# Hybrid decoder layer on eight cores: dense weights rounded to bf16 from DRAM to DRAM, and the ring filled from the rounded copy in all four blocks

## What was changed

The cast into the ring and the write-out of the slot are gone. GpSimd's queue now casts each piece from `wy` straight to `wbf`, DRAM to DRAM, with two such transfers in flight: five after the sample state loads, fifteen after the sample constants, all ahead of the input loads of block 1, and the last six at the start of period 1. SyncE fills the ring from `wbf` in block 0 as well. The loads of pieces 0 and 1 now stand in SyncE's queue behind the sample state outputs.

```diff
-            for p in (0, 1, *range(YSLOTS, NY)):
-                sp_keep_y(e, p)
-            for n in range(NY, NBLK * NY):
-                ...
+            for n in (0, 1, *range(YSLOTS, NBLK * NY)):
+                sp_y_in(e, n)
...
-        def sp_keep_y(e, p):
+        def sp_y_in(e, n):
+            b, p = divmod(n, NY)
+            if n >= YSLOTS:
+                name, *key = y_done(*divmod(n - YSLOTS, NY))
+                e.wait_ge(*on(name, *key))
+            elif n >= YSLOTS - 2:
+                name, *key = x_done(0, n - YSLOTS + NX)
+                e.wait_ge(*on(name, *key))
+                e.wait_ge(*on(f"kept{n - YSLOTS + NX}"))
+            else:
+                e.wait_ge(*(on("states_pe.wk_q", 7) if p else on("states_pe.xa", 3)))
+            if b == 0:
+                e.wait_ge(*on(f"rounded{p % 2}", p))
             w = 3072 if p < 8 else 4096
-            e.wait_ge(*y_in(0, p))
-            e.dma_start(out=wbf[p, :, 0:w], in_=y_piece(0, p)[:, 0:w]).then_inc(*land(f"ykept{p % YSLOTS}", p))
+            e.dma_start(out=y_piece(b, p)[:, 0:w], in_=wbf[p, :, 0:w]).then_inc(*land(f"yring{n % YSLOTS}", b, p))
...
                 if b == 1:
-                    for p in range(YSLOTS, NY):
-                        pool_y_cast(e, p)
+                    for p in range(20, NY):
+                        pool_round(e, p)
...
-                    pool_y_cast(e, 2)
-                    pool_y_cast(e, 3)
+                    for p in range(5):
+                        pool_round(e, p)
                     after_hgrn(e, GR[SAMPLE])
                     e.dma_start(out=RB[SAMPLE].csts, in_=csts_d).then_inc(*land("csts_r"))
-                    pool_y_cast(e, 0)
+                    for p in range(5, 20):
+                        pool_round(e, p)
                 if b + 1 < NBLK:
                     pool_norm_in(e, GR[b + 1])
-                if b == 0:
-                    pool_y_cast(e, 1)
...
-        def pool_y_cast(e, p):
-            ...
+        def pool_round(e, p):
+            if p >= 2:
+                e.wait_ge(*on(f"rounded{p % 2}", p - 2))
             w = 3072 if p < 8 else 4096
-            e.dma_start(out=y_piece(0, p)[:, 0:w], in_=wy[p, :, 0:w]).then_inc(*land(f"ycast{p % YSLOTS}", 0, p))
+            e.dma_start(out=wbf[p, :, 0:w], in_=wy[p, :, 0:w]).then_inc(*land(f"rounded{p % 2}", p))
```

More of the change, by code:

```diff
@@ L561, in y_in @@
             b = min(b, NBLK - 1)
-            return on(f"{'yring' if b else 'ycast'}{(b * NY + p) % YSLOTS}", b, p)
+            return on(f"yring{(b * NY + p) % YSLOTS}", b, p)
         def x_piece(b, p, n=512):
@@ L606, in sp @@
             for p in (2, 3):
-                sp_keep_y(e, p)
+                sp_y_in(e, p)
             e.wait_ge(*on("states_act.G_tm"))
```

## What the kernel has to compute

```python
h = _rmsnorm(x, norm_mix_g)
u = h @ w_in                    # 1024 -> [HGRN2 | RWKV-7 | 2 x 1024 gates]
o_a, s_a_new = _hgrn2_branch(u_a, ...)
o_b, s_b_new = _rwkv7_branch(u_b, ...)
x = x + (sigmoid(u_ga) * (o_a @ w_a_out) + sigmoid(u_gb) * (o_b @ w_b_out)) @ w_out
h2 = _rmsnorm(x, norm_mlp_g)
x = x + square(relu(h2 @ w_up)) @ w_down         # d_ff = 4096
y = _rmsnorm(x, norm_final_g)
# x_prompt (8, 2048, 1024), x_sample (128, 4, 1024), all float32; one layer
```

## Baseline

| | |
|---|---|
| median of 3 runs (lowest to highest) | 1609.2 us (1607.64 to 1628.67) |
| the profiled execution: its time, its span | 1601.22 us, 1599.7 us |
| granted clock of the eight cores, in that execution | 0.897 to 0.907 |
| PE busy, DVE, ACT | 1357.5 us (85%), 843.1 us (53%), 761.3 us (48%) |
| casts of dense pieces of 1024 KB, issue to landing | 18, median 10.8 us |
| write-outs of them to `wbf` | 18, median 7.1 us |
| ring loads of 1024 KB from `wbf` | 54, median 4.9 us |
| GpSimd's queue (q0) | 60.66 MB, 19.4% of 16 engines' span |

### Its profile

The page is one execution under the profiler, slowest core; times in us unless marked ns, Lnnn a source line. Parts: engine busy times, 40 slices in busy tenths (PEclk is TensorE's granted clock), DMA queues, the critical chain, the costliest instruction groups (busy, mean ns, idle before and its releaser), DMA issues.

```text
span 1599.7 us, 32905 instructions; the slowest of 8 cores (1574.1 to 1599.7 us)
## 1 busy us (share of the span) xinstructions
PE 1357.5 (85%) x13094; PEld 701.6 (44%) x13094; DVE 843.1 (53%) x1513; ACT 761.3 (48%) x1404; POOL 52.4 (3%) x96
## 2 busy tenths in 40 slices
PE   3785577669879987899989989899899899988996
PEld 1332356424334444544444455444444554444452
DVE  2358855464185844445376645472867453644232
ACT  3675255343376434355576343574773444423021
POOL 1000000000000000010000000000000000100000
PEclk9886555679999998899989999999999999998998
DMA  9994960369965776256423231364222221652241
GB/s 208 176 253 77 179 184 24 78 163 203 231 183 158 181 172 168 64 174 221 145 72 118 101 107 55 138 223 137 84 96 102 81 81 41 212 173 93 81 158 59
DMA packets 69796, 218.19 MB, mean 136 GB/s; under 512 B 29136, under 2 KB 37712, under 8 KB 53136
## 3 DMA queue, kind: packets, MB, share of 16 engines
q1 hardware_dynamic: 45088, 128.16, 23.7%
q0 software_dynamic: 20528, 60.66, 19.4%
q10 hardware_dynamic: 4032, 27.26, 5.0%
HBM read 204.25 MB, written 48.47 MB: 158 GB/s over the span
## 4 chain that ended last, share of the span: by engine, by line
PE 71%; DVE 10%; ACT 9%; issue 6%; DMA 3%; SPq 0%; ACTq 0%; DVEq 0%; POOL 0%; POOLq 0%
PE ps L1255 15%; PE ps L1239 15%; PE ps L1163 7%; PE ps L783 5%; PE ps L893 5%; PE ps L1206 3%; PE ps L1217 2%; PE ps L990 2%; PE ps L966 1%; DVE sb_arx L1795 1%; PE ps L978 1%; PE ps L984 1%; DMA sb_xring<-wbfx 1%; DMA sb_yring<-wbf 1%; ACT sb_arx L1450 1%
## 5 line engine op out<-in xcount | busy, mean ns | idle before, releaser
L1239 PE MATMUL ps<-sb_hT,sb_yring 128*128 128x512 bf16 x1024 | 243.8, 386 | 0.9 <-ACT sb_hT L1585 0.9
L1255 PE MATMUL ps<-sb_yring,sb_ary 128*128 128x512 bf16 x1024 | 242.4, 388 | 0.9 <-DVE sb_arx L1795 0.7
L1591 ACT ACTIVATE sb_ary<-ps 128x512 f32<-128x512 f32 x128 | 75.8, 596 | 161.9 <-PE ps L1239 148.3
L1255 PEld LDWEIGHTS ps<-sb_yring,sb_ary 128*128 128x128 bf16 x1024 | 96.3, 99 | 119.6 <-issue 18.5
L1934 DVE TENSOR_TENSOR sb_ary<-sb_ary 128x512 bf16<-128x512 f32 x128 | 87.2, 690 | 115.9 <-ACT sb_ary L1591 115.3
L1239 PEld LDWEIGHTS ps<-sb_hT,sb_yring 128*128 128x128 bf16 x1024 | 95.0, 99 | 114.5 <-issue 15.8
L1163 PE MATMUL ps<-sb_hT,sb_yring 128*128 128x512 bf16 x512 | 122.9, 386 | 8.5 <-DMA sb_yring<-wbf 6.1
L1795 DVE TENSOR_TENSOR sb_arx<-ps,sb_arx 128x512 bf16<-128x512 f32 x80 | 55.3, 691 | 91.6 <-PE ps L990 91.1
L1908 DVE SCALAR_TENSOR_TENSOR sb_ary<-sb_ary,ps 128x512 f32<-128x512 f32 x64 | 43.5, 686 | 104.3 <-PE ps L1206 104.3
L1945 DVE TENSOR_TENSOR sb_ary<-sb_ary,ps 128x512 f32<-128x512 f32 x64 | 43.8, 687 | 103.5 <-PE ps L1255 103.5
L1450 ACT CAST sb_arx<-ps 128x512 bf16<-128x512 f32 x80 | 46.8, 585 | 108.0 <-PE ps L978 107.1
(11 more groups left out here) (406 smaller groups left out, 2369.4 us busy)
## 6 DMA issues: line engine op xcount, KB each, us to landing
sb_yring<-wbf SPq DMA_DIRECT2D x54, 1024.0 KB, 4.9
sb_xring<-wbfx ACTq DMA_DIRECT2D x24, 1024.0 KB, 5.4
sb_yring<-wy POOLq DMA_DIRECT2D x18, 1024.0 KB, 10.8
wbf<-sb_yring SPq DMA_DIRECT2D x18, 1024.0 KB, 7.1
sb_yring<-wbf SPq DMA_DIRECT2D x24, 768.0 KB, 6.9
sb_ary<-xp POOLq DMA_DIRECT2D x16, 512.0 KB, 7.0
y_p<-sb_ary POOLq DMA_DIRECT2D x16, 512.0 KB, 4.3
sb_yring<-wy POOLq DMA_DIRECT2D x8, 768.0 KB, 10.5
```

What stands on the lines that cost most here:

```text
L1239: m = e.matmul(p, wu[:, k, (fb % 4) * 128:(fb % 4 + 1) * 128], h[:, k, 0:n], start=k == 0, stop=k == 7)
L1255: m = e.matmul(p, M.aT[:, k, i * 128:i * 128 + r], wd[k // 8][:, k % 8, :], start=k == 0, stop=k == 15)
L1591: e.activation(M.rl[s % 2][:, 0:n], pst[next(bank)][:, 0:n], AF.Relu)._wait_ge(*on("up_mm", b, s)).then_inc(*inc("rl", b, s))
```

## Timing with the edit

Slower: a run takes 8.9% more time than it did.

| | before | with the change |
|---|---|---|
| median (lowest to highest) | 1608.42 us (1605.98 to 1637.48, 6 runs) | 1754.34 us (1747.29 to 1908.92, 6 runs) |
| ratio, 95% interval | | 1.0894 (1.0867 to 1.0922) |
| span of the profiled execution | 1599.7 us | 1752.5 us |

The kernel is 9% slower (the interval leaves out executions in which one die ran at a lower clock). The two spans are 152.8 us apart, and GpSimd's issues show where: its loads of block 0's residual, which mark the start of period 1, are issued at 480.4 us instead of 358.3, 122.1 us later; from there to the input loads of block 2 it takes 360.9 us instead of 335.0. The rest is about 5 us. These are the slowest cores, 6 before and 3 with the change. By the medians of the eight cores the start is 119.9 us later, and the stretch to block 2's inputs takes 355.8 us instead of 332.0.

What follows compares the result with a forecast made beforehand. It took TensorE to bound period 1, with the ring ahead of the matmuls. From 1609.2 us it took 8 us given back and added 3 us for slower small loads: 1604 us, 1587 to 1626 eight times in ten.

Steps and rivals of the forecast that it cites:

- What bounds period 1, and what the change gives back there: Period 1: TensorE bounds it, the ring kept ahead of the matmuls; 6.4 us and perhaps some issue time return, 8 us together.
- The price of the roundings beside the small transfers: Period 0 with twenty casts: slower small decay loads and first two ring loads cost 3 us; DMA free 77 us from 200 to 320.
- Which small transfers were on the path: Period 0: the sample group's small decay loads and the first two ring loads get slower, 3 us put on that.
- The rate: Period 0, GpSimd's queue: 6.0 us per MB, so fifteen pieces (14.25 MB) take 86 us, the last issued near 315 us.
- The rival that was named: DRAM to DRAM at 9 us per MB, fifteen pieces 128 us, inputs and decay loads 30 us late, 1635 us; no own chance.

## Review

### Why the prediction was wrong

The forecast was 1604 us, no change; measured were 1754.3 us, 146 us more than before. A rounding is here one transfer that reads a dense piece in float32 from DRAM and writes it to DRAM in bf16. Period 0 is the stretch with the recurrent branches of block 0 and of the sample group, period 1 the one with block 1's branches and block 0's dense part. The main cause: the twenty roundings of period 0 keep all DMA engines full from 170 to 380 us, and the small transfers of the sample group's state, which form a chain in which each waits for the one before, hardly get through beside them. With the twenty left out the kernel took 1630.4 us, so they cost 124 us.

- **What bounds period 1, and what the change gives back there.** It said that the ring was ahead of the matmuls and that 8 us would come back, 6.4 of them a wait for a branch weight. That something comes back is shown, the size and the place are not. With the last six roundings moved out of the way, period 1 took 329.5 us by the median of the eight cores, before the change 332.0, which is within the spread of the cores, and a branch-weight wait of 14.3 us stood in it. With the roundings in strips of 1024 elements it took 317.9 us, and every core (314.8 to 321.8) was quicker than any before the change (325.4 to 335.1). The granted clock of period 1 was higher too on the slowest core, 0.96 and 0.95 in these two runs against 0.93, so that not all of it need be the lighter traffic. A small slip beside it: between the waits of 6.4 and 4.6 us that were named as the longest stands one of 4.7 us for VectorE.
- **The price of the roundings beside the small transfers.** This is the step that failed. It put 3 us on slower small transfers and first ring loads. In place of 3 us stood some 150: three waits in period 0 of 24.3 us (state outputs), 19.4 us (a branch weight) and 79.8 us (a state load), and 26 us near 520 us, where the first ring loads waited behind the six roundings at the start of period 1 (by the medians of the eight cores the period took 355.8 us, and 329.5 us in the run in which the six came later). The step asked whether the DMA engines had 77 us free between 200 and 320 us, which they had, and not how long one transfer of 32 KB or 1 MB takes while two roundings are always in flight. State outputs that landed within 14.6 us took up to 108.5 us, and a write of 32 KB, which takes 1.9 us with no rounding in flight, took 34.4 us when roundings ran beside it.
- **Which small transfers were on the path.** Named were the decay loads and the ring loads. Not named were the outputs of the sample's HGRN2 state: they look like results that nobody waits for, but the loads of the RWKV-7 state reuse their memory and stand behind them in SyncE's queue. Those loads were issued at 323.7 us instead of 197.5 us. How late the outputs were did not decide the time, though. The slowest output took 68.9 to 169.0 us on the eight cores, and ScalarE waited 74.1 to 81.4 us for the state load on every one. In the run in which only the last six roundings were moved, the slowest core issued these loads at 273.0 us, 51 us sooner, and the first still landed after 109.5 us, at 382.5 us. The last rounding of period 0 landed at 381.8 us in the changed kernel. From 320 to 380 us SyncE's queue moved 727 packets, in the ten us behind that 7488. So with whole-piece roundings the chain stood nearly still until they had ended, whichever of its transfers was the one caught.
- **The rate.** 6.0 us per MB was taken from casts into SBUF. DRAM to DRAM took 0.972 x 40 / 4.33 = 9.0 us per MB when nearly alone (320 to 360 us), and a piece of 1024 KB started every 9.8 us (326 to 365 us). The sum also took the fifteen pieces as 14.25 MB of 1024 KB, while the rate is in MB of a million bytes: 14.9 of those, so 90 us where it has 86. The last of the twenty was issued at 365 us, not 315. Block 1's inputs were not what this held up in the changed kernel: they were issued at 439 us behind TensorE's chain, 73 us after GpSimd had reached them. But as the state chain went on only when the last rounding had landed, a later end of the twenty is a later end of period 0. That is argued from the landing times; no run changed the rate alone. With the twenty behind the state loads, the kernel still took 1721.5 us, since the input loads and the 32 KB write now met them.
- **The rival that was named** (9 us per MB, inputs and decay loads 30 us late, 1635 us) had the rate right, and missed by 119 us for the same reason as the forecast: it let the small transfers be late by the time that the bulk runs over, and not by what each of them waits beside it.

Why are small transfers held up so much? Three runs changed packets and no bytes. Rounded in rows of 256 elements instead of whole pieces, the highest landing time of a state output fell from 108.5 to 40.7 us, the 32 KB write beside the roundings took 11.6 us instead of 34 to 37, and the kernel took 1666.7 us: 88 of 146 us came back with the same traffic. A piece then took 12.5 us instead of 9.8, and some of the relief may be that slower pace. With strips of 1024 elements it was 1705.3 us, but there 39 of the 49 us came back in period 1, where TensorE's wait for the first ring loads fell from 41.6 to 4.6 us; period 0 was 10.6 us shorter. And with the state's own transfers in rows of 4 and 8 KB instead of 256 and 512 B, the slowest output landed after 32.8 us, and the kernel took 1708.6 us. So the length of the round packets and the number of small ones both count, which a mere want of bandwidth does not explain. The two queues in the changed kernel from 320 to 340 us (packets, MB, share of 16 engines), and in the one with strips of 1024:
```profile
q0 software_dynamic: 99, 2.20, 98.5%
q1 hardware_dynamic: 204, 0.05, 1.3%
```
```profile
q0 software_dynamic: 1091, 1.99, 90.5%
q1 hardware_dynamic: 522, 0.13, 6.9%
```
The queue of the state moves 204 packets of 256 B beside 99 of about 22 KB, and 522 beside 1091 of about 2 KB. Shorter packets of the roundings let more of its packets through in the same time, while the roundings move nearly the same bytes. The Trainium skill, page "DMA: Bandwidth & Descriptors", section "Queues, rings and completion order", says that each DMA engine goes round its queues packet by packet. The traces agree in direction. They do not show how many small packets go in one turn: there were about two for each packet of a rounding in the first case and one for two in the second. That rule of the turns is therefore argued, and only its effect is shown. Not tried: one rounding in flight instead of two, and the same casts with SBUF as their goal in period 0.

### What to carry to other kernels

Filling idle DMA time is free only for transfers that nothing waits for: before bulk traffic is moved beside a phase, list the small transfers of that phase that wait for each other (outputs too, if their memory is reused), and price each by its landing time beside full engines, not by its bytes. Share of busy DMA time says whether the bulk fits; it says nothing on what the bulk does to latency. If bulk must run beside such a chain, cut it into short rows: of the runs that kept all the work this came closest, at 1666.7 us, and it too was slower than the kernel before the change. Starting the chain's loads ahead of the bulk gave back 33 us alone (1721.5 us), as the next transfers, a write of 32 KB and the loads of it, then met the bulk.

### What was not expected of the hardware

- Beside whole-piece roundings the queue with the state loads moved 727 packets in 60 us, and 7488 in the 10 us after the last rounding had landed.
- A write of 32 KB from SBUF to DRAM, 128 rows of 256 B, took 1.9 us with no rounding in flight, 5.2 us in the kernel before (one cast into SBUF had been issued 2.6 us ahead), 11.6 us beside roundings in rows of 512 B out, and 34.4 and 37.4 us beside roundings of whole pieces.
- Casting from float32 to bf16 took 9.0 us per MB written when the goal was DRAM, against 6.0 us per MB for the queue that cast into SBUF in period 1 (2 of its 24 MB were not cast). Counted with what is read, that is 13.0 MB in 38.9 us, 334 GB/s at DRAM, and 46 MB in 145 us, 319 GB/s, the latter with other queues beside it. The Trainium skill, page "DMA: Bandwidth & Descriptors", section "Specifications", gives about 358 GB/s as a core's share of DRAM. Both rates lie under it; no run here isolates that limit.
- Rows a sixteenth as long (256 elements) slowed the roundings by about a quarter only: a piece of 1024 KB started each 12.5 us on average, each 9.8 us when whole.
- The granted clock stayed at 0.50 (1.2 GHz) from 160 to 400 us in the changed kernel, where it had been back at 0.59 and more from 240 us on before: TensorE was busy at most 21.1 of 40 us in each stretch from 200 to 400 us, and not at all from 320 to 360. The clock thus stayed low as long as the stall lasted; what that alone cost was not measured.
